# Norms between the parts of a decoder trunk: the third tile's scaling ahead of the fourth tile's update of the residual

## The edit

VectorE's program is reordered by one call: the third tile's `scale(2)`, with its wait for ScalarE's `square(2)`, stands ahead of the fourth tile's `update(i, 3)` and not behind it. The programs of the other engines stay as they are.

```diff
                     post(i, 2)
                     update(i, 2)
                     post(i, 3)
+                    scale(2)
                     update(i, 3)
-                    scale(2)
                     scale(3)
                     lower(2)
                     lower(3)
```

## The computation

```python
def rmsnorm(x, g):
    y = x * lax.rsqrt(jnp.mean(x * x, axis=-1, keepdims=True) + EPS)
    return y * g

for layer in range(2):
    f = swiglu(rmsnorm(h, g[N_FFN1_PRE]), ffn_w_gu[layer, 0], ffn_w_down[layer, 0])
    h = h + 0.5 * rmsnorm(f, g[N_FFN1_POST])
    hn = rmsnorm(h, g[N_MIX_PRE])
    m = even_mixer(hn, ...) if layer % 2 == 0 else gla_mixer(hn, ...)
    h = h + rmsnorm(m, g[N_MIX_POST])
    c = mem_cross_attention(rmsnorm(h, g[N_XA_PRE]), rmsnorm(mem, g[N_MEM_NORM]), ...)
    h = h + rmsnorm(c, g[N_XA_POST])
    f = swiglu(rmsnorm(h, g[N_FFN2_PRE]), ffn_w_gu[layer, 1], ffn_w_down[layer, 1])
    h = h + 0.5 * rmsnorm(f, g[N_FFN2_POST])
```

## Baseline

| | |
|---|---|
| time, median of 3 runs | 2206.42 us (2205.71 to 2206.72) |
| profiled execution, its own time | 2203.32 us |
| its span | 2201.6 us |
| granted TensorE clock, mean | 1.000 |
| TensorE (PE) busy | 2181.0 us (99%) |
| VectorE (DVE) busy | 1458.9 us (66%) |
| ScalarE (ACT) busy | 1125.9 us (51%) |

### Its profile

One profiled execution on the slowest core, in us unless ns is written; L12 is line 12 of the kernel. 1 busy time (PEld: TensorE's weight loads), 2 busy tenths in 40 slices (PEclk: granted clock), 3 DMA queues, 4 the chain that ended last, 5 costly groups with the idle time before them and its releaser, 6 DMA issues.

```text
span 2201.6 us, 36639 instructions
## 1 busy us (share of the span) xinstructions
PE 2181.0 (99%) x13844; PEld 1943.8 (88%) x13844; DVE 1458.9 (66%) x2187; ACT 1125.9 (51%) x1881; POOL 108.6 (5%) x102
## 2 busy tenths in 40 slices
PE   9999999999999999999999999999999999999999
PEld 8999888765888899998899998887858888999987
DVE  7888535797666598874388885345266666888732
ACT  6555534467554555563265554245345546555531
POOL 0000000575000000000000000000000000000000
PEclk9999999999999999999999999999999999999999
DMA  4333332221352233333323333322304422333332
GB/s 162 107 104 96 115 104 74 77 86 39 125 172 67 77 115 105 105 109 101 115 87 105 103 97 115 108 88 82 100 27 145 154 77 77 105 105 105 108 100 79
DMA packets 61953, 221.44 MB, mean 101 GB/s; under 512 B 7953, under 2 KB 8081, under 8 KB 61858
## 3 DMA queue, kind: packets, MB, share of 16 engines
q1 hardware_dynamic: 57456, 208.69, 29.0%
q10 hardware_dynamic: 4402, 11.46, 1.5%
HBM read 218.03 MB, written 2.10 MB: 100 GB/s over the span
## 4 chain that ended last, share of the span: by engine, by line
PE 91%; DVE 6%; ACT 1%; issue 1%; DMA 0%; POOL 0%; DVEq 0%; SPq 0%; POOLq 0%; ACTq 0%
PE ps L2082 12%; PE ps L2084 12%; PE ps L2083 12%; PE ps L2178 11%; PE ps L2180 11%; PE ps L2179 11%; PE ps L479 6%; PE ps L480 5%; PE ps L481 5%; PE ps L2018 1%; DVE e_sc L1746 1%; DVE e_max L1745 1%; DVE w_lo L417 1%; DVE e_sc L1761 1%; PE ps L2566 0%
## 5 line engine op out<-in xcount | busy, mean ns | idle before, releaser
L417 DVE TENSOR_TENSOR w_lo<-w_raw,w_hi 128x1024 fp32r<-128x1024 f32 x206 | 256.7, 1249 | 362.2 <-ACT w_hi L412 361.3
L412 ACT ACTIVATE w_hi<-w_raw 128x1024 fp32r<-128x1024 f32 x210 | 221.6, 1057 | 319.7 <-PE ps L2180 224.5
L2082 PE MATMUL ps<-t_hi,w_hi 128*128 128x256 f32 x1280 | 362.3, 283 | 1.1 <-ACT tmp L843 1.1
L2083 PE MATMUL ps<-t_lo,w_hi 128*128 128x256 f32 x1280 | 362.2, 283 | 0.0
L2084 PE MATMUL ps<-t_hi,w_lo 128*128 128x256 f32 x1280 | 362.2, 283 | 0.0
L2082 PE MATMUL ps<-x_hi,w_hi 128*128 128x256 f32 x960 | 271.7, 283 | 0.0
L2083 PE MATMUL ps<-x_lo,w_hi 128*128 128x256 f32 x960 | 271.7, 283 | 0.0
L2084 PE MATMUL ps<-x_hi,w_lo 128*128 128x256 f32 x960 | 271.7, 283 | 0.0
L1475 DVE TENSOR_TENSOR w_lo<-f,w_hi 128x1024 fp32r<-128x1024 f32 x152 | 186.2, 1225 | 123.0 <-ACT w_hi L830 123.0
L479 PE MATMUL ps<-x_hi,w_hi 128*128 128x256 f32 (+1 forms) x736 | 250.9, 341 | 0.5 <-ACT g_v L1239 0.2
L2082 PEld LDWEIGHTS ps<-t_hi,w_hi 128*128 128x128 f32 x1280 | 245.7, 192 | 1.3 <-ACT tmp L843 1.3
(11 more groups left out here) (350 smaller groups left out, 4311.9 us busy)
## 6 DMA issues: line engine op xcount, KB each, us to landing
w_raw<-in_wstream SPq DMA_DIRECT2D x310, 512.0 KB, 3.3
w_raw_odd<-in_wstream SPq DMA_DIRECT2D x80, 512.0 KB, 3.4
tmp<-in_post_gains ACTq DMA_DIRECT2D x8, 512.0 KB, 4.9
gain_bc<-in_gains ACTq DMA_DIRECT2D x7, 512.0 KB, 3.8
h<-in_x SPq DMA_DIRECT2D x4, 512.0 KB, 6.0
c_mem<-in_mem ACTq DMA_DIRECT2D x2, 1024.0 KB, 4.9
out_dram<-h SPq DMA_DIRECT2D x3, 512.0 KB, 2.7
c_gain<-in_mem_gains ACTq DMA_DIRECT2D x2, 512.0 KB, 6.4
```

What stands on the lines that cost most here:

```text
L412: nc.scalar.activation(weights(v)[0], raw(v), ACT.Copy).then_inc(w_hi_ready, 1)
L417: nc.vector.tensor_tensor(wl, raw(v), wh.bitcast(f32), ALU.subtract).then_inc(w_ready, 1)
L2082: nc.tensor.matmul(dst, wh[:, at], xh[:, b, :], start=first, stop=False, skip_group_check=True)
L2083: nc.tensor.matmul(dst, wh[:, at], xl[:, b, :], start=False, stop=False, skip_group_check=True)
```

## Forecast, written ahead of the run

TensorE was taken to bound the kernel, busy 99% of the span; 0.6 us lost at four joints and 0.55 us won at the even mixer come to nothing measurable. Forecast 2206.4 us, between 2205.2 and 2207.9 us.

## Timing with the edit

About level: a run takes 0.3% more time than it did.

The changed kernel is slower: 2211.62 us (median of 8 runs, 2210.94 to 2213.57) against 2205.78 us before (median of 8 runs, 2204.88 to 2206.72), 5.84 us more. The ratio is 1.003, with a 95% interval of 1.0021 to 1.004.

The account below looks back on a forecast made before the run.

Parts of the forecast that it names:

- Four look alike: Of five joints where the order changes, four were taken as alike; one near 1110 us was read, four costing about 0.6 us.
- The products of the first half cover ScalarE's copies: At the four like joints, ScalarE's copies of the third tile come later, but the first half's products cover them; no cost.
- The late fourth tile: At four joints the fourth update slips 2.2 us; TensorE then waits 0.1 to 0.2 us for that tile, about 0.6 us together.
- The joint into the even mixer: Where the 1.1 us wait lies, the third scale starts earlier: 0.85 us won, about 0.3 us taken back by the fourth tile.
- The way to a slower kernel that was named: ScalarE's late fourth-tile square delays Strassen sums at three FFN entries by some 1.2 us each, about 2211 us; slower: 0.04.

## Afterwards

### Why the prediction was wrong

The prediction was no change, 2206.4 us and 2207.9 us at most; the kernel took 2211.62 us against 2205.78 us.

**The main cause** is a wait of TensorE of 1.89 us, made by the change, at each of the two joints (the passages from one part to the next) that lead out of a cross attention into an FFN. VectorE's update of the fourth tile moved about 2.3 us back; ScalarE's square of that tile waits for it; behind the square in ScalarE's queue stood a copy of the second tile's second half out of PSUM, which nothing else held from 764.32 us on and which began at 768.04 us; and TensorE's program lets the third unit's products start only when the copies of both halves are done. With that copy alone put ahead of the square, and the change otherwise whole, the kernel took 2206.47 us, 1.0003 (0.9994 to 1.0012) of before. With the change at these two joints alone it took 2212.66 us, 1.0033 of before; at the other three alone 2205.66 us, 1.0004.

**"Four look alike."** This is the step that failed. Of the five joints the prediction took four to be alike; it read one joint, between two FFNs, and counted four times its cost, 0.6 us in all. At two of the four the change cost a wait of 1.89 us more. VectorE's rows are indeed alike at the four, and so were TensorE's, since in the order of before TensorE waited at none of them. But a wait that is always met in time leaves no row. Two of the four joints place the transposed second tile in the banks of the third and the fourth unit's products and so have one dependency more, which stands in TensorE's program alone. The program asks for it ahead of the third unit, whose own bank was free by then; the late copy empties the fourth unit's. In the order of before the copy had begun at 763.69 us and TensorE's product came at 764.57 us, 0.30 us after its end.

**"The products of the first half cover ScalarE's copies."** Said of the third tile's copies, this held: they came later and no wait for them of more than 0.2 us appeared. But ScalarE's queue also held a copy of the second tile behind the square, and that one was not covered at these two joints. The prediction named ScalarE's square ahead of "the third tile's copies" and missed the first entry behind it.

**The late fourth tile.** Foreseen was 0.1 to 0.2 us a joint, 0.6 us over four. Without the copy's wait the four joints cost 1.13 us, 0.28 us each. Where the joint was read, third to fourth transposes took 4.02 us (1115.66 to 1119.68) for 3.71 us before (1111.61 to 1115.32), 0.31 us more, and the third came 0.08 us sooner. The mechanism was right and the size about half of what was measured. With the second tile's copy put ahead of the square the kernel's 2206.47 us lie inside the predicted range, so this term alone would not have made the prediction wrong.

**The joint into the even mixer.** Foreseen were 0.85 us won and 0.3 us given back; measured, from the second tile's transposes to the third's, 9.33 us (360.95 to 370.28) became 8.51 us (360.66 to 369.17), 0.82 us won, and from the third's to the fourth's 3.70 us (370.28 to 373.98) became 4.29 us (369.17 to 373.46), 0.59 us given back. The gain was sized right; what the fourth tile takes back was twice the forecast.

**The way to a slower kernel that was named** had the time right, about 2211 us (its own terms, three times 1.2 us on 2206.4 us, give 2210 us), and the cause wrong. It rightly saw the late square hold ScalarE's queue, but looked at the third tile's copies behind it, and put 1.2 us on each of three FFNs through the late sums of tiles from which an FFN's Strassen products are formed. With the second tile's copy put ahead of the square, the last copy that those sums need still started, at one FFN, 15.2 us behind the second tile's transposes (773.01 and 757.83 us) and not 14.0 us as before (769.52 and 755.51 us): the 1.2 us were there, TensorE's weight loads waited some 0.2 us at each of the three FFNs, and the loss was gone.

**The clock.** The forecast had no term for it. Behind the second of the two waits the granted clock was 0.57 from 1864 to 1868 us, near the lower of its two levels (1.2 and 2.4 GHz), after 4 us in which TensorE was busy for 2.11 us; from the third tile's transposes to the fourth's it took 7.10 us there and 5.88 us at the first joint, where the clock held, so the fall cost 1.2 us. The Trainium skill ("TensorE: Matmul & The Clock Gate", section "What's actually happening") says that the array's clock follows how busy it has been lately. The same section of the Trainium skill says of a kernel's start that how many products run at the lower level varies between runs of one kernel. These traces agree, in mid-kernel: the same 1.89 us wait was followed by a fall at one joint of the changed kernel (0.57) and not at the other (1.00), and at both (0.66) in the run that had the change there alone.

### What to carry to other kernels

Before a step is moved back on one engine, follow the whole in-order queue of the engine that waits for it: everything behind the waiting entry is held, also work on other tiles that has long been ready, and the first entry matters more than the tile that is late. Joints that look alike in the trace can differ in waits that have always been met in time, so read the waits in the program at each joint, above all where the buffers' places depend on the neighbouring part. Ask there too whether a wait demands more than its own buffer needs: here the third unit waited for a copy out of another unit's bank (that a narrower wait would have been enough is read from the program and was not run). If such an order is wanted, move the ready work ahead of the entry that waits: here one line on ScalarE took the ratio from 1.003 to 1.0003.

### What the runs showed of the hardware that was not expected

A wait of 1.89 us of TensorE was followed in three of four places by a stretch of 4 or 5 us with a mean granted clock of 0.57 or 0.66, and in one place (765 to 775 us of the changed kernel, 1.00) by no fall; two of these falls cost 1.2 and 1.5 us. In the even mixer, around a wait of 3.2 us that all these kernels have, the clock held at 1.00 in the profiled execution of before and fell to 0.70 in that of the kernel with the change at the joints not behind a cross attention (490 to 495 us), and the mixer as a whole took 2.6 us longer in the profiled execution of after, where it fell too: a difference of spans is to be read by stretch before it is put down to a change.
